# Where the independent dense products stand between the steps of the delta stage's chain

## The chip, the cores and the metric

One core of one Trainium2 chip runs the whole kernel. The metric is the device time of one launch in microseconds. The engines are named as in the profile: PE is TensorE's matmul, PEld its weight loads, DVE VectorE, ACT ScalarE, POOL GpSimd, SP the queue that issues the weight loads from memory.

## What is computed

A sequence of 512 tokens of width 1024 goes through two transformer blocks, in float32. This case is about the first block's mixer, of which the core is:

```python
def first_block(x, ...):
    h = rmsnorm(x, norm_gain[l])
    proj = jnp.einsum('btd,dc->btc', h, w_in[l])
    (dn_q, dn_k, dn_v, dn_z, dn_b, dn_a, df_q, df_k, df_v, df_z) = jnp.split(proj, COL_OFFSETS, axis=-1)
    o_dn = gated_deltanet_group(dn_q, dn_k, dn_v, dn_z, dn_b, dn_a, ...)
    o_df = diff_attention_group(df_q, df_k, df_v, df_z, ...)
    x = x + jnp.einsum('btc,cd->btd', jnp.concatenate([o_dn, o_df], axis=-1), w_out[l])

def gated_delta_rule(q, k, v, g, beta):          # chunks of 64 tokens, 4 heads of 128
    m = jnp.where(strict, jnp.einsum('bhncd,bhnsd->bhncs', k_beta, kc) * decay, 0.0)
    lmat = m + jnp.eye(CHUNK, dtype=m.dtype)
    sol = lax.linalg.triangular_solve(lmat, rhs, left_side=True, lower=True, unit_diagonal=True)
    u, w = sol[..., :dv], sol[..., dv:]
    def step(state, inp):
        v_new = u_i - jnp.einsum('bhcd,bhdv->bhcv', w_i, state)
        ...
```

The second block (two feed-forward parts, retention, sparse attention) follows it and is most of the kernel.

## The kernel before

**Products in three parts.** A float32 product of a weight block and an activation is made of three faster ones: each operand is split into a high part (`w_hi`, `x_hi`) and the rest (`w_lo`, `x_lo`), and `mm3` issues hi\*hi, lo\*hi and hi\*lo into one accumulator. ACT makes `w_hi` of a loaded block (L814), POOL makes `w_lo` (L2544); a ring of four blocks is in flight.

**The delta stage.** The 512 tokens are worked in four parts of 128 tokens (two chunks of 64 each), n = 0 to 3, one after the other. In each, PE issues a chain in which nearly every step needs a result that DVE or ACT has brought out of PSUM. Each step of four heads is one call of `four`:

- the head of a part: `gcb` (L2186, the decays transposed), `N0` and `A0` (`qkv` by `qkv`), then `U0` (L2192, a transpose of `Tm`, in the profile `dn_inv`), which waits for a chain of DVE steps from L1545 to L1559 with ACT's exponentials L1072 to L1074 in it;
- the inverse by doubling, l = 0 to 4. In each level comes `Z` (`dn_inv_t` by `dn_join` or `dn_join_b`), which waits for DVE's subtraction L1582 of the level before; for l > 0 the transpose `Tt` (L2200); then `dU` (`dn_y` by `dn_inv`), which waits for ACT's copy of `Z` (L1079) and DVE's copy of `Tt` (L1575). Behind `dU` stand the transposes `kt` (l = 0, L2207) and `vt` (l = 1, L2209);
- `u` and `wT`, then for each of the two chunks `wS` (with the state), and `dS` and `o`, which wait for DVE's L1606.

**Points.** Between these steps PE's program, and ACT's and DVE's, call `aside()`: 18 points for each part, numbered through from -2. Part n has the points 18n to 18n+17; its points 18n and 18n+1 stand between `A0` and `U0`, 18n+2 between `U0` and the first `Z`, 18n+3+2l between `Z`/`Tt` and `dU` of level l, 18n+4+2l between `dU` of level l and the next `Z` (or `u`), 18n+13 behind `wT`, and 18n+14 to 18n+17 behind `wS`, `dS`, `wS` and `o`/`dS`. As 18 is even, the odd points of a level always lie between `Z` and `dU` and the even ones between `dU` and `Z`.

At a point PE issues first **dense units**: the products of the projections that the chain doesn't need (`ASIDE_DENSE`: the attention's queries, keys, values and the gates). A unit is one `mm3`, three products with 512 columns; 8 units make a block of weights, 32 the values `dv`. `dense_points()` gives each of the 160 units its point, from the counts in `STRETCHES` and the weights in `SHARE`. Then come sums of squares for normalisations (`hn`, `ho`, in the profile `square,const`), at points that follow from where a dense result ends (`norm_point`, `dense_done`) or from `HO_POINT`. From point 36 on (n = 2 and 3) the even points also hold the steps of the attention: scores `S` (`dqk`), `PT` (L2165, transposes of `score`) and `PV` (`prob_t` by `dv`). ACT and DVE do their parts of these at the same points of their own programs: ACT's `aside()` takes, in this order, the copy `PTs`, the rsqrt pairs L851/L853 of a norm, the evacuation of a finished dense result (L1008), the split of the next weights (L814), squares (L827, L834), and at odd points the exponentials L1051.

**PSUM banks.** `_p = (5 + _delta % 3, 1)`: every step of the chain and every `hn` or `ho` takes the next of the three banks 5, 6 and 7 in PE's order, and `begin(key)` waits until the step that had the bank before has been evacuated.

Of the kernel before, what the change touches and what calls it, by code (L numbers as in the profile page):

```python
# [230 lines left out]
def aside_units():  # L231

    return [(key, u) for key in ASIDE_DENSE for u in range(32 if key[0] == "dv" else 8)]


def dense_points():

    units, points = aside_units(), []
    for count, first, last in STRETCHES:
        share = [SHARE[p % POINTS] for p in range(first, last + 1)]  # L240
        for t in range(count):
            p = first + next(i for i in range(len(share)) if sum(share[:i + 1]) * count > t * sum(share))
            if points and units[len(points)][1] == 0:
                p = max(p, points[-1] + 1)
            points.append(max([p] + points[-1:]))
    assert len(points) == len(units)
    return points


ASIDE_UNITS = aside_units()  # L250
DENSE_POINTS = dense_points()


# [2423 lines left out]
```

## Time and profile before

| | us |
|---|---|
| median of 3 runs (lowest, highest) | 2032.47 (2032.17, 2033.34) |
| the profiled execution's own time | 2034.1 |
| its span in the profile | 2032.3 |
| PE busy in the span | 1990.3 (98%) |
| the delta stage, from the first `gcb` (109.58) to the last `PV` (354.44) | 245 |

The span counts from the first to the last instruction on the engines; the execution's own time is 1.8 us longer. A group's "idle before" is the time in which its engine did nothing just ahead of it. In a timeline the start of a row is what to go by on PE: successive products overlap, and their ends are modelled.

### The profile page before, as it was taken

What the parts mean: (1) busy time and instruction counts of PE and PEld (TensorE: products, weight loads), DVE (VectorE), ACT (ScalarE), POOL (GpSimd) and SP (SyncE); (2) the same over time, 40 slices, a digit from 0 to 9 for tenths busy, and PEclk for the clock granted to TensorE, in tenths of its full rate; (3) what the DMA queues carried; (4) which work ended last, traced back from release to release, by engine and by line L of the source; (5) the groups of instructions that cost most, each with busy time, mean ns of one, the idle gap of its engine ahead of it and who ended that gap; (6) DMA issues with size and microseconds to landing.
All of it is one profiled execution on the core that took longest, in us unless ns stands there. A gap on an engine that the chain in (4) does not pass through costs nothing.

```text
span 2032.3 us, 30372 instructions
## 1 busy us (share of the span) xinstructions
PE 1990.3 (98%) x11366; PEld 1701.6 (84%) x11366; DVE 865.1 (43%) x1502; ACT 736.1 (36%) x1116; POOL 937.8 (46%) x1220
## 2 busy tenths in 40 slices
PE   7999999999999999999999999999999999999998
PEld 6688777799999999688888888888888888888887
DVE  7754675822222224995442334333334452222112
ACT  5543454432222224534444232333333332222222
POOL 5432212544444565543332545454444664555564
PEclk9999999999999999999999999999999999999999
DMA  5211101222222233221111322222222222223232
GB/s 187 83 56 49 42 32 34 72 93 91 89 89 93 95 102 104 73 94 63 63 63 42 110 82 90 73 89 83 78 83 73 94 94 93 93 93 99 98 104 83
DMA packets 49754, 168.68 MB, mean 83 GB/s; under 512 B 6400, under 2 KB 8576, under 8 KB 49664
## 3 DMA queue, kind: packets, MB, share of 16 engines
q1 hardware_dynamic: 46192, 161.37, 23.8%
q10 hardware_dynamic: 3472, 6.03, 0.9%
q8 instruction: 66, 1.08, 0.2%
q14 instruction: 24, 0.20, 0.0%
HBM read 165.29 MB, written 2.10 MB: 82 GB/s over the span
## 4 chain that ended last, share of the span: by engine, by line
PE 90%; DVE 7%; ACT 2%; issue 1%; DMA 1%; ACTq 0%; DVEq 0%
PE slot L2028 88%; DVE ix_score L1850 1%; DVE square L1785 1%; DVE x_lo L1803 0%; DVE xt L1795 0%; DVE dqk L1358 0%; DMA ix_rot<-rotations 0%; PE slot L2463 0%; DMA h<-x_t 0%; PE slot L2200 0%; PE slot L2165 0%; DVE aq L1788 0%; DVE ak L1788 0%; DVE ix_score L1833 0%; DVE qkv L1408 0%
## 5 line engine op out<-in xcount | busy, mean ns | idle before, releaser
L2544 POOL TENSOR_TENSOR w_lo<-w_raw,w_hi 128x256 fp32r<-128x256 f32 x1216 | 937.6, 804 | 1084.0 <-ACT w_hi L814 831.8
L2028 PE MATMUL slot<-x_hi,w_hi 128*128 128x264 f32 (+1 forms) x1864 | 642.7, 345 | 0.1
L2028 PE MATMUL slot<-x_hi,w_lo 128*128 128x264 f32 (+1 forms) x1864 | 629.5, 338 | 0.0
L2028 PE MATMUL slot<-x_lo,w_hi 128*128 128x264 f32 (+1 forms) x1864 | 627.5, 337 | 0.0
L2028 PEld LDWEIGHTS slot<-x_hi,w_hi 128*128 128x128 f32 x1864 | 350.9, 188 | 46.9 <-issue 7.6
L2028 PEld LDWEIGHTS slot<-x_lo,w_hi 128*128 128x128 f32 x1864 | 350.2, 188 | 39.0
L2028 PEld LDWEIGHTS slot<-x_hi,w_lo 128*128 128x128 f32 x1864 | 351.0, 188 | 37.6 <-issue 1.4
L814 ACT ACTIVATE w_hi<-w_raw 128x1024 fp32r<-128x1024 f32 x216 | 226.4, 1054 | 321.7 <-PE slot L2028 312.8
L2028 PE MATMUL slot<-f_hi,w_hi 128*128 128x264 f32 (+2 forms) x550 | 173.6, 316 | 0.0
L2028 PE MATMUL slot<-f_hi,w_lo 128*128 128x264 f32 (+2 forms) x550 | 173.3, 315 | 0.0
L2028 PE MATMUL slot<-f_lo,w_hi 128*128 128x264 f32 (+2 forms) x550 | 172.9, 314 | 0.0
L1697 DVE TENSOR_TENSOR xt<-slot,rs 128x528 f32<-128x528 f32 (+1 forms) x44 | 30.8, 700 | 218.2 <-PE slot L2028 218.2
L2028 PEld LDWEIGHTS slot<-f_lo,w_hi 128*128 128x128 f32 x550 | 103.5, 188 | 7.1
L2028 PEld LDWEIGHTS slot<-f_hi,w_hi 128*128 128x128 f32 x550 | 103.5, 188 | 7.0
L2028 PEld LDWEIGHTS slot<-f_hi,w_lo 128*128 128x128 f32 x550 | 103.4, 188 | 6.5
L2028 PE MATMUL slot<-w_hi,x_hi 128*128 128x512 f32 (+1 forms) x288 | 103.1, 358 | 4.2 <-DVE ak L1788 4.2
L895 ACT ACTIVATE f_hi<-xt 128x528 f32 (+3 forms) x44 | 28.1, 639 | 216.9 <-DVE xt L1700 216.9
L2028 PE MATMUL slot<-w_hi,x_lo 128*128 128x512 f32 (+1 forms) x288 | 98.9, 343 | 0.0
L2028 PE MATMUL slot<-w_lo,x_hi 128*128 128x512 f32 (+1 forms) x288 | 98.8, 343 | 0.0
L1723 DVE SCALAR_TENSOR_TENSOR h<-slot,h 128x528 f32<-128x528 f32 (+2 forms) x17 | 11.3, 668 | 192.7 <-PE slot L2028 192.7
L883 ACT ACTIVATE w_hi<-w_raw 128x1024 fp32r<-128x1024 f32 x88 | 91.9, 1045 | 0.0
L2028 PE MATMUL slot<-mixed_hi,w_hi 128*128 128x512 f32 x168 | 69.6, 414 | 11.4 <-POOL w_lo L2544 9.5
(342 smaller groups left out, 2819.9 us busy)
## 6 DMA issues: line engine op xcount, KB each, us to landing
w_raw<-weights SPq DMA_DIRECT2D x304, 512.0 KB, 3.2
h<-x_t ACTq DMA_DIRECT2D x4, 512.0 KB, 6.2
dec<-decays ACTq DMA_DIRECT2D x4, 264.0 KB, 3.3
const<-consts SPq DMA_DIRECT2D x1, 576.0 KB, 6.5
at_rot<-rotations ACTq DMA_DIRECT2D x1, 528.0 KB, 5.3
ix_rot<-rotations ACTq DMA_DIRECT2D x1, 528.0 KB, 6.8
rt_rot<-rotations ACTq DMA_DIRECT2D x1, 528.0 KB, 3.7
out<-h SPq DMA_DIRECT2D x2, 256.0 KB, 2.3
```

The source lines that it names most:

```text
L814: nc.scalar.activation(w_hi[b % RING][:], w_raw[b % RING][:], ACT.Copy).then_inc(s_hi, 1)
L883: nc.scalar.activation(w_hi[b % RING][:], w_raw[b % RING][:], ACT.Copy).then_inc(s_hi, 1)
L895: nc.scalar.activation(f_hi[:, g * 2 + (first + j), c0:TT], xt[j][:, c0:TT], ACT.Copy).then_inc(s_xhi, 1)
L1697: nc.vector.tensor_tensor(oo, psu, nn, ALU.mult).then_inc(evac_in(up, g)[0], 1)
L1723: V.sig(nc.vector.scalar_tensor_tensor(hh, src, 0.5, hh, ALU.mult, ALU.add), *evac_at(key))
L1785: V.own(nc.vector.tensor_tensor(other[rows], other[rows], tab(1)[rows], ALU.mult))
L1850: ins = nc.vector.scalar_tensor_tensor(score[n - 1][:, 0:w], relu[s % 2][:, a, 0:w], iw[:, n, 2 * j + a:2 * j + a + 1], before, ALU.mult, ...
L2028: return nc.tensor.matmul(out, lhsT, rhs, start=start, stop=stop)
L2544: nc.gpsimd.tensor_tensor(w_lo[j][:, piece], w_raw[j][:, piece], w_hi[j][:, piece].bitcast(F32), ALU.subtract).then_inc(s_lo, 1)
```

## The change

Two lines in `dense_points()`: a unit whose turn falls on an even point greater than 0 is given the odd point before it.

```diff
         for t in range(count):
             p = first + next(i for i in range(len(share)) if sum(share[:i + 1]) * count > t * sum(share))
+            if p > 0 and p % 2 == 0:
+                p -= 1
             if points and units[len(points)][1] == 0:
                 p = max(p, points[-1] + 1)
             points.append(max([p] + points[-1:]))
```

The two lines behind it are as before: the first unit of a result goes at least one point behind the last unit of the result ahead of it, and no unit goes ahead of its predecessor. So a few units stay on even points: one each at 4, 8 and 12, two at 0, 16 and 32, five at 36 and four at 52. The number of units is the same, and so is every step of the chain, every operand and every DMA. Since `norm_point` and `dense_done` are computed from the same table, some sums, rsqrts, evacuations and weight splits come a point earlier too. In units at the points of the four parts, before and after:

```
n=0, points  0..17: 2 4 1 1 2 2 3 1 2 2 3 1 2 2 2 3 1 4   ->  2 5 0 3 1 4 0 3 1 4 0 3 1 3 0 4 2 5
n=1, points 18..35: 3 2 2 1 3 1 3 1 2 2 2 2 2 2 2 3 2 1   ->  0 4 0 4 0 4 0 3 0 4 0 4 0 2 2 5 0 1
n=2, points 36..53: 5 2 1 2 2 2 2 2 2 2 2 2 2 1 2 1 4 2   ->  5 3 0 4 0 4 0 4 0 4 0 4 0 3 0 1 4 4
n=3, points 54..71: 2 3 1 2 2 1 3 1 3 1 3 1 3 1 2 3 2 0   ->  0 4 0 4 0 4 0 4 0 4 0 4 0 3 0 5 0 0
```

The first place is a level of the inverse in part n = 1, in PE's program. In it `dn_y,dn_inv` is `dU`, `dn_inv_t,dn_join` the `Z` of the next level, L2200 its transpose `Tt`, and each three rows of `w_` and `x_` are one dense unit. Before:

```order
L2028 MATMUL slot<-dn_y,dn_inv 128x128 x4
L2028 MATMUL slot<-w_hi,x_hi 128x512
L2028 MATMUL slot<-w_hi,x_lo 128x512
L2028 MATMUL slot<-w_lo,x_hi 128x512
L2028 MATMUL slot<-w_hi,x_hi 128x512
L2028 MATMUL slot<-w_hi,x_lo 128x512
L2028 MATMUL slot<-w_lo,x_hi 128x512
L2028 MATMUL slot<-dn_inv_t,dn_join 128x128 x4
```

The same place of the changed program, with the lines 2 higher:

```order
L2030 MATMUL slot<-w_lo,x_hi 128x512
L2030 MATMUL slot<-dn_y,dn_inv 128x128 x4
L2030 MATMUL slot<-dn_inv_t,dn_join 128x128 x4
L2202 MATMUL slot<-const,dn_inv_t 128x128 x4
L2030 MATMUL slot<-w_hi,x_hi 128x512
L2030 MATMUL slot<-w_hi,x_lo 128x512
L2030 MATMUL slot<-w_lo,x_hi 128x512
```

The two units between `dU` and the next `Z` now stand ahead of `dU`, behind the level's transpose.

The second place is the head of part n = 1 on PE: L2192 is `U0`, `dn_inv_t,dn_join` the first `Z`. Before:

```order
L2192 MATMUL slot<-const,dn_inv 128x128 x4
L2028 MATMUL slot<-w_hi,x_hi 128x512
L2028 MATMUL slot<-w_hi,x_lo 128x512
L2028 MATMUL slot<-w_lo,x_hi 128x512
L2028 MATMUL slot<-w_hi,x_hi 128x512
L2028 MATMUL slot<-w_hi,x_lo 128x512
L2028 MATMUL slot<-w_lo,x_hi 128x512
L2028 MATMUL slot<-dn_inv_t,dn_join 128x128 x4
```

And in the changed program:

```order
L2030 MATMUL slot<-w_hi,x_lo 128x512
L2030 MATMUL slot<-w_lo,x_hi 128x512
L2194 MATMUL slot<-const,dn_inv 128x128 x4
L2030 MATMUL slot<-dn_inv_t,dn_join 128x128 x4
L2030 MATMUL slot<-w_hi,x_hi 128x512
```

Between `gcb` and the first `Z` of this part stand 4 units now instead of 7: three have gone to the point ahead of `gcb` or behind `Z`.

The third place is level 0 of part n = 2 on PE: `square,const` are sums of squares (`ho1` of the finished part, `hn13` of the attention's keys), L2207 is `kt`, `dqk` are scores, L2165 transposed probabilities. Before:

```order
L2028 MATMUL slot<-square,const 128x512
L2028 MATMUL slot<-dn_y,dn_inv 128x128 x4
L2207 MATMUL slot<-const,qkv 128x128 x4
L2028 MATMUL slot<-x_hi,w_hi 128x512
L2028 MATMUL slot<-x_hi,w_lo 128x512
L2028 MATMUL slot<-x_lo,w_hi 128x512
L2028 MATMUL slot<-x_hi,w_hi 128x512
L2028 MATMUL slot<-x_hi,w_lo 128x512
L2028 MATMUL slot<-x_lo,w_hi 128x512
L2028 MATMUL slot<-square,const 128x512
L2028 MATMUL slot<-dqk 128x384 x2
L2165 MATMUL slot<-const,score 128x128
```

And in the changed program:

```order
L2030 MATMUL slot<-square,const 128x512 x2
L2030 MATMUL slot<-dn_y,dn_inv 128x128 x4
L2209 MATMUL slot<-const,qkv 128x128 x4
L2030 MATMUL slot<-dqk 128x384 x2
L2167 MATMUL slot<-const,score 128x128
```

The sum `hn13` stands ahead of `dU` now, beside `ho1`. With the rotation of banks this gives `kt` the bank that `hn13` had, which ACT's L851 frees; before, `kt` had the bank of `Z`.

## Rows read from the trace of the kernel before

**Rows 1.** The page: busy time of the engines, granted clock, ACT's weight split.

```profile
PE 1990.3 (98%) x11366; PEld 1701.6 (84%) x11366; DVE 865.1 (43%) x1502; ACT 736.1 (36%) x1116; POOL 937.8 (46%) x1220
PEclk9999999999999999999999999999999999999999
...
L814 ACT ACTIVATE w_hi<-w_raw 128x1024 fp32r<-128x1024 f32 x216 | 226.4, 1054 | 321.7 <-PE slot L2028 312.8
```

**Rows 2.** The page: the chain that ended last, by engine.

```profile
PE 90%; DVE 7%; ACT 2%; issue 1%; DMA 1%; ACTq 0%; DVEq 0%
```

**Rows 3.** Windows of the four parts: busy time by engine, granted clock.

```profile
109.00:161.40 52.40, 51.36 (x307) 42.64 (x306) 26.42 (x40) 17.69 (x28) 18.70 (x24) 1.00 0.18 62
161.40:211.90 50.50, 49.53 (x311) 42.73 (x310) 23.34 (x37) 17.20 (x24) 12.24 (x16) 1.00 0.15 52
211.90:284.70 72.80, 70.28 (x405) 53.85 (x404) 48.09 (x122) 38.72 (x80) 14.71 (x20) 0.98 0.11 37
284.70:364.00 79.30, 73.38 (x427) 55.59 (x426) 53.85 (x131) 41.99 (x87) 15.52 (x20) 0.98 0.10 34
```

**Rows 4.** Timeline, part n = 1, level 3: start us, us, engine, operation.

```profile
182.80 0.48 PE L2028 MATMUL slot<-w_hi,x_hi 128*128 128x512 f32 x1
183.08 0.69 DVE L1575 COPY dn_inv<-slot 128x512 f32<-128x512 f32 x1 [2.47 <-PE slot L2200]
183.87 1.13 PE L2028 MATMUL slot<-dn_y,dn_inv 128*128 128x128 f32 x8
184.75 0.48 PE L2028 MATMUL slot<-w_hi,x_hi 128*128 128x512 f32 x1
185.04 0.69 DVE L1582 TENSOR_TENSOR dn_inv_t<-dn_inv_t,slot 128x512 f32<-128x512 f32 x1 [0.67 <-PE slot L2028]
186.23 1.05 PE L2028 MATMUL slot<-dn_inv_t,dn_join_b 128*128 128x128 f32 x8
188.94 1.05 PE L2028 MATMUL slot<-dn_y,dn_inv 128*128 128x128 f32 x8
189.75 0.47 PE L2028 MATMUL slot<-w_hi,x_hi 128*128 128x512 f32 x1
```

**Rows 5.** Timeline, the head of part n = 1.

```profile
161.39 0.60 PE L2186 MATMUL slot<-const,dn_y 128*128 128x128 f32 x4
161.82 1.95 PE L2028 MATMUL slot<-qkv 128*128 128x128 f32 x16
167.07 0.60 PE L2192 MATMUL slot<-const,dn_inv 128*128 128x128 f32 x4
169.00 0.68 DVE L1570 COPY dn_inv_t<-slot 128x512 f32<-128x512 f32 x1
169.79 1.13 PE L2028 MATMUL slot<-dn_inv_t,dn_join 128*128 128x128 f32 x8 [0.72 <-DVE dn_qg L1567]
```

**Rows 6.** Timeline, part n = 2, level 0: the stall and what follows.

```profile
222.93 1.28 ACT L841 ACT_TABLE_LOAD   x1
225.48 0.58 ACT L1008 ACTIVATE dqk<-slot 128x512 f32<-128x512 f32 x1
227.43 0.59 ACT L1079 ACTIVATE dn_y<-slot 128x512 f32<-128x512 f32 x1
228.07 2.05 PE L2028 MATMUL slot<-dn_y,dn_inv 128*128 128x128 f32 x8 [1.97 <-ACT dn_y L1079]
229.91 1.06 PE L2207 MATMUL slot<-const,qkv 128*128 128x128 f32 x4
232.52 1.02 PE L2028 MATMUL slot<-square,const 128*128 128x512 f32 x2
```

**Rows 7.** Timeline, the head of part n = 3.

```profile
288.39 0.63 ACT L1072 ACTIVATE dn_join<-dn_join 128x512 f32<-128x512 f32 x1 [2.66 <-DVE dn_join L1549]
290.08 1.13 PE L2028 MATMUL slot<-square,const 128*128 128x512 f32 x2 [1.59 <-ACT dn_qg L1074]
```

**Rows 8.** Timeline, part n = 3, level 2.

```profile
317.56 1.13 PE L2028 MATMUL slot<-dn_y,dn_inv 128*128 128x128 f32 x8 [0.60 <-ACT rs L851]
```

## The prediction, made before the changed kernel ran

> **What bounds the kernel now.** I read the page first: PE is busy for 98% of the span, at full clock in all of its slices [rows 1], and the chain that ended last runs over PE for 90% [rows 2]. PE issues in order, so in the delta stage a microsecond in which it has nothing to do is a microsecond of the time; what DVE and ACT take matters only where PE waits for them. The windows of the four parts show how little it waits: PE lacks 1.0 us in parts n = 0 and 1, 2.5 in n = 2, 5.9 in n = 3, of which most is the stage's end [rows 3]. DVE has work for less than half of parts 0 and 1 and for two thirds of 2 and 3, where the attention's steps stand at the even points. So the dense units are cover: they don't hasten anything, they fill what the chain leaves. The question is only whether they stand where the chain is late.
>
> **How late the chain is.** The timeline of one level gives all that is needed [rows 4]. One unit takes about 0.72 us (two from 184.75 to 186.23, 1.48 with the entry). Odd side: `Tt` gives way to the next row at 182.80, DVE's copy starts 0.28 later, takes 0.69, and `dU` starts at 183.87, 1.07 us behind `Tt`. With one unit in between PE loses 1.07 - 0.72 = 0.35, and `dU` itself, after a wait, gives way after 0.88 us instead of 0.81 (188.94 to 189.75). A level with one unit at its odd point so loses about 0.4 us; with two or more nothing. Even side: `dU` gives way at 184.75, DVE's L1582 runs from 185.04 to 185.73, and with the 0.1 us that `dU` took after DVE's copy on the odd side the next `Z` can start at 185.83: 1.08 us behind `dU`. The two units there hid it.
>
> **What the change takes and gives, point by point.** Work on PE is the same; only idle time changes.
>
> Parts 0 and 1, even points, nothing of the attention there yet. No unit left between `dU` and the next step at points 10, 26, 28 and 30: 1.08 + 0.07 = 1.15 us each. At 34, between `wS` and `o`, L1606 is a DVE operation of the same size; I take 1.15 again. Where `kt` or `vt` stands behind `dU` (6, 22, 24), its four transposes hide about 0.4 (a `gcb` of the same form takes 0.43, 161.39 to 161.82 [rows 5]): 0.75 each. At 8 and 12 one unit stays: 0.4 each. Together 5.75 + 2.25 + 0.8 = 8.8 us. At point 2 a sum hides all but 0.15.
>
> The head of part 1. `gcb` starts at 161.39, `Z` at 169.79, just behind DVE's copy of `U0` (169.00 to 169.68) [rows 5]: the 8.4 us are DVE's chain, and PE still waited 0.72 of them with seven units inside. Four are left, so PE is idle for 3 x 0.72 = 2.15 us more. The head of part 2 keeps its eight units, part 0 its seven.
>
> The head of part 3. The sum `hn11` waits 1.59 us for ACT's exponentials, which free its bank [rows 7]. Two units move from behind to ahead of `gcb`; DVE's L1545 there was late for its own queue, so the later `gcb` doesn't delay it, and that alone costs nothing. But the evacuation of `dqk7` (0.6 by its like in [rows 6]), a weight split (1.05 [rows 1]) and a square (about 0.6) now stand in ACT's queue ahead of the exponentials that begin at 288.39; I have `hn11` start 1.0 us later, of which PE gets 0.4 back behind it: 0.6.
>
> The third place (points 37 to 40). Before, `dU` waited 1.97 us for ACT's copy of `Z` at 227.43, which stood behind a table load, an rsqrt pair, the evacuation of `dqk5` at 225.48, a split and a square [rows 6]. These last three now come a point earlier, in a gap of ACT's, and PE has two units and a sum more ahead of `dU`, so that this wait goes. A new one comes: `kt` takes the bank of `hn13`, freed by an L851 behind exponentials which wait for DVE's reduction behind a norm. My estimate from the queue: the three rows that come earlier let the table load start at 224.1 instead of 222.93; load and rsqrt pair end at 226.75, DVE's norm and reduction take 2.3 behind them, exponentials 1.0, L851 0.7. That is 230.8 for `kt`, 1.8 us idle. The scores behind it then start at 231.3, where before they started at 232.52 + 0.95 = 233.5: 2.2 us gained, 0.2 lost again in the next level, where DVE is the later one. Net -2.0. Without the new wait it would be -3.8, with a clock that falls again (below) -0.2.
>
> Other even points of parts 2 and 3 cost nothing: scores, `PT` and `PV` of 1.0 to 2.1 us stand there, against the 1.08 that are needed. If they didn't hide it, each of the eight levels would cost up to 1.15.
>
> Odd points and point 16 that had one unit and now have two or more: 3, 7, 11, 16, 23, 25, 49, 59, 63, 65, 67, eleven at 0.4, and 61, where `dU` waited 0.60 for an rsqrt [rows 8] and 0.7 goes: 5.1 us gained.
>
> Sum: 8.8 + 0.15 + 2.15 + 0.6 - 2.0 - 5.1 = +4.6 us.
>
> **The clock.** The 1.97 us of idle time were followed by products at the lower of TensorE's two clocks (granted 0.98 over the part [rows 3]): `dU` took 1.84 us up to `kt` at 229.91 instead of 0.88, `kt` and two units 2.61 instead of 1.8: 1.8 us lost. Waits of 1.59 [rows 7] and 0.72 [rows 5] were followed by none. The change makes two longer ones: in the head of part 1 PE is idle for 2.15 + 0.72 = 2.9 us, in that of part 3 for 1.59 + 1.4 (the units gone) less `hn11`'s later start counted already, about 2.6. I take a fall behind each, 3.6 us. Bounds: none, and three with the one at `kt` (1.8, between 1.59 and 1.97).
>
> The Trainium skill's page "TensorE: Matmul & The Clock Gate", section "A second HAM failure mode: psum-queue depth-cycling", tells of a kernel in which frequent short idles between groups of matmuls made the clock fall and rise again and again; no row here shows it, since the short waits of parts 0 and 1 left the granted clock at 1.00 [rows 3]. By that page the new waits of every level could be enough, which is the fourth rival below.
>
> So the forecast is 4.6 + 3.6 = +8.2 us. On the profiled execution's own 2034.1 us that is 2042.3; this execution was 1.6 above the median of the runs, and on 2032.47 the forecast is **2040.7 us**, +0.40%. What a measurement of this kernel can tell from no change is about 0.2%, 4.1 us.
>
> **Rivals.** *The clock holds* behind all waits: +4.6, 2037.1 us. For it: behind the waits of 0.72 and 1.59 us the first product took 1.13 us, as behind a short wait, and only behind 1.97 us 2.05 [rows 4 to 7]; against it: the new ones are longer than the one that did it.
>
> *A third fall*, behind `kt`: 8.2 + 1.8 = +10.0, 2042.5 us. It hangs on 0.2 us of idle time.
>
> *Grouping itself pays, and the kernel is not slower.* The stage has 26 fewer groups of units (44 instead of 70 between chain steps). If entering one cost PE time that the chain steps don't give back, fewer would be a gain. The rows show 1.48 for two units, 0.31 to 0.32 for a group's first product against 0.23 for the others, but the chain step ahead gives way 0.08 sooner (0.81, against 0.89 before another chain step), so I take nothing. At 0.08 it would be 2.1 us, 2038.6; it decides from 8.2 - 4.1 = 4.1 us, 0.16 us a group, and at 0.2 the time would be 2035.5, no change. That is more than twice what the rows allow.
>
> *The clock falls in the levels too.* Five uncovered waits of 1.15 us at 1.8 us each: +9, 2049.7 us. For it only that they come close together, 5.5 us apart; against it a granted clock of 1.00 in parts 0 and 1 and waits of up to 1.59 without a fall.
>
> **How the numbers follow.** Forecast (two falls) 0.42; clock holds 0.17; third fall 0.17; grouping pays 0.09; clock falls in the levels 0.06; a wait that I don't see, either way, 0.09. The range takes in the clock holding with group entries at 0.08 (2037.1 - 2.1 = 2035.0), and above it three falls with 3 us of waits unseen (2045.5); outside are the fourth rival and part of the last case. Slower by over 0.2% (above 2036.5): the forecast, the third and fourth cases, most of the clock holding, half of the grouping, together 0.80; within 0.2% 0.15; faster 0.05, only from the unseen.
>
> **What the changed profile would show.** DVE's L1582 as releaser of PE with 0.8 us shown (the idle time counts from the end of `dU`'s record) at four places in parts 0 and 1, and L1606 once; a wait of 2.5 to 3 us for DVE's L1567 or L1570 ahead of the first `Z` of part 1 and a PEclk below 1.00 in that part, where it was 1.00; the 1.97 us behind L1079 gone and one of about 1.8 for an ACT L851 ahead of L2209; `hn11` waiting over 2 us; the window of part 1 about 8 to 9 us longer, that of part 2 about 2 shorter. After the stage, nothing: the same work on the same PE, later by the sum. The prediction fails if DVE answers `dU` sooner than in 1.08 us, if ACT frees `kt`'s bank in time, or if the clock behaves otherwise than behind the one wait that I can go by.

## The result, and the profile after

The changed kernel takes 2042.1 us (median of 5 runs, 2040.57 to 2042.25), the kernel before 2032.17 in the same comparison (2031.42 to 2033.34). The ratio is 1.0046, with a 95% interval of 1.0034 to 1.0058: 9.4 us slower, between 6.9 and 11.8. The forecast was 2040.7. All line numbers of the changed kernel are two higher than in the listing above.

The profiled execution took 2040.57 us, its span is 2038.8, 6.5 more than before. The first view is the windows of the four parts, cut at the `gcb` products that begin them and at the last `PV` (window, length; busy us and count of PE, PEld, DVE, ACT, POOL; granted clock; DMA share, GB/s). They answer to [rows 3].

```profile
109.04:164.25 55.21, 53.17 (x312) 44.25 (x311) 26.63 (x40) 17.77 (x26) 17.44 (x23) 1.00 0.20 68
164.25:223.39 59.14, 51.00 (x302) 43.51 (x301) 24.86 (x37) 17.09 (x24) 12.09 (x16) 0.94 0.11 36
223.39:295.49 72.10, 69.59 (x412) 54.58 (x411) 48.79 (x126) 38.69 (x80) 15.35 (x20) 1.00 0.11 37
295.49:361.93 66.44, 63.06 (x397) 50.98 (x395) 47.04 (x118) 34.14 (x76) 15.02 (x20) 1.00 0.10 33
```

The same cuts of before lie at 109.58, 161.39, 211.94, 284.71 and 354.44, which gives 51.81, 50.55, 72.77 and 69.73 us. The four parts together grew from 244.86 to 252.89, by 8.0 us; the remaining -1.5 of the span lies outside them (the first `gcb` came 0.54 sooner, and what follows the stage took 1.0 less, likely because before's profile has a fall of the granted clock there, which the last section shows, and this one has none). The two profiled executions also lie on different sides of their medians, before's 1.9 above and this one 1.5 below, so that they differ by less than the comparison's 9.4. The parts no longer hold the same number of units: 41, 33, 40 and 32, in place of 38, 36, 38 and 34. With 0.70 us a unit taken off (what each further one adds to a group: four take 2.87 us, two 1.48), what is left, idle time and time at the lower clock, grew by 1.3 us in part 0 and 10.7 in part 1, and fell by 2.1 and 1.9 in parts 2 and 3. So nearly all of the loss is in part 1, the only one whose granted clock fell.

The waits of PE between 109 and 375 us say where (line waited for: us in total, times, longest).

```profile
PE slot L2030 <- DVE dn_qg L1569: 4.1, 1, 4.1
PE slot L2030 <- issue: 3.8, 7, 0.8
PE slot L2030 <- ACT dn_qg L1076: 2.8, 2, 2.2
...
PE slot L2209 <- ACT rs L853: 1.3, 1, 1.3
...
PE slot L2030 <- DVE xt L1608: 0.9, 1, 0.9
PE slot L2030 <- DVE dn_inv_t L1584: 0.8, 1, 0.8
```

The first is the head of part 1, the only one much longer than forecast (2.5 to 3). Six of the seven under "issue" (0.39 at points 6, 22 and 24, 0.82 or 0.83 at 10, 26 and 28) and those for L1608 (point 34) and L1584 (point 30) are the uncovered even points. L1076 is `hn11` at the head of part 3, with 2.21 us in place of 1.59 [rows 7]. The 1.97 us behind ACT's copy of `Z` [rows 6] are gone, and `kt` (L2209) waits 1.28 for an L853. Two waits that before didn't have, 0.33 and 0.41 us for DVE's scores (L1520), stand at transposed probabilities of part 2.

An uncovered level, point 26, in the timeline: `dU` has no unit behind it, and `Z` starts 1.88 us after it. With a unit behind it a `dU` that hadn't waited gives way after 0.81 [rows 4]. The view puts the 0.82 down to "issue", because DVE's row was done just before; by its size and its place it is the wait for L1584.

```profile
192.47 1.05 PE L2030 MATMUL slot<-dn_y,dn_inv 128*128 128x128 f32 x8
194.35 1.13 PE L2030 MATMUL slot<-dn_inv_t,dn_join_b 128*128 128x128 f32 x8 [0.82 <-issue]
```

The head of part 1, against [rows 5]:

```profile
164.25 0.60 PE L2188 MATMUL slot<-const,dn_y 128*128 128x128 f32 x4
...
168.07 1.05 ACT L816 ACTIVATE w_hi<-w_raw 128x1024 fp32r<-128x1024 f32 x1
...
169.20 3.69 POOL L2546 TENSOR_TENSOR w_lo<-w_raw,w_hi 128x256 fp32r<-128x256 f32 x4 [8.89 <-ACT w_hi L816]
169.27 1.22 DVE L1562 TENSOR_TENSOR dn_join<-dn_n,const 128x512 f32<-128x512 f32 x1
...
170.41 1.21 DVE L1564 TENSOR_TENSOR dn_decay<-dn_decay,const 128x512 f32<-128x512 f32 x1
171.72 0.69 DVE L1567 TENSOR_TENSOR dn_attn<-slot,dn_decay 128x512 f32<-128x512 f32 x1
172.33 1.10 DVE L1569 TENSOR_TENSOR dn_qg<-qkv,dn_qg 128x512 f32<-128x512 f32 x1
174.14 2.05 PE L2030 MATMUL slot<-dn_inv_t,dn_join 128*128 128x128 f32 x8 [4.08 <-DVE dn_qg L1569]
...
176.83 0.63 PE L2030 MATMUL slot<-w_lo,x_hi 128*128 128x512 f32 x1
```

Two things stand here. From `gcb` to `Z` it is 9.89 us, not the 8.40 of before, because three rows of DVE's chain took 1.22, 1.21 and 1.10 us; before, each took 0.68 or 0.69. They lie beside POOL's low half of a weight split, which began 4.95 us behind `gcb`, just ahead of the first of the three; before it began 6.38 behind `gcb` (167.77), when the first two were done. And the granted clock fell during the wait of 4.08 us, and behind it PE ran at the lower level: the dense products show 0.63 where they otherwise show 0.39, and four units took from 175.84 to 180.18, 4.34 us in place of 2.87.

### The profile page after: what moved, and what is told of

It is laid out like the page before. It is cut to its first block, busy times and chain, and to the rows that moved or that the text cites. A ratio compares the mean times of both kernels' runs of the same rounds, so it can differ in the third digit from the quotient of the medians.

```text
span 2038.8 us, 30372 instructions
## 1 busy us (share of the span) xinstructions
PE 1989.7 (98%) x11366; PEld 1704.8 (84%) x11366; DVE 865.2 (42%) x1502; ACT 736.1 (36%) x1116; POOL 936.1 (46%) x1220
## 4 chain that ended last, share of the span: by engine, by line
PE 89%; DVE 7%; ACT 2%; issue 1%; DMA 1%; ACTq 0%; DVEq 0%
PE slot L2030 88%; DVE ix_score L1852 1%; DVE square L1787 1%; DVE x_lo L1805 0%; DVE xt L1797 0%; DMA h<-x_t 0%; PE slot L2202 0%; PE slot L2167 0%; PE slot L2465 0%; ACT rs L853 0%; DVE aq L1790 0%; DVE ak L1790 0%; DVE ix_score L1835 0%; DMA w_raw<-weights 0%; DVE qkv L1410 0%
```

## The experiments

Each kernel is the changed one or the one before with one edit; the diff says against which. "Stage" is the sum of the four parts' windows. Before it is 244.86 us, after 252.89. Microseconds of the comparisons are the ratio's, on 2032.

**Parts 2 and 3 alone, and parts 0 and 1 alone.** Against the changed kernel:

```diff
-            if p > 0 and p % 2 == 0:
+            if p > 36 and p % 2 == 0:
```

> The regrouping acts only in parts 2 and 3 (points 37 and later); parts 0 and 1 keep the order of before. Theory (the loss is made where an even point loses all its cover between two products of the chain, and parts 2 and 3 have few such points, while the third place gets its stall of 1.97 us removed and the odd points a second unit): part 2 is 2.1 us and part 3 1.9 us shorter in the trace of after, so about 2028.2 against a before of 2032.2, and gcb of part 3 follows gcb of part 2 about 2 us sooner than before. Rival (grouping the products costs the same everywhere, the loss in parts 0 and 1 being only its share): half of the loss, 2037. Rival (the gain of parts 2 and 3 came only because parts 0 and 1 had handed units over, 14 ahead): within 0.2% of before, 2032.

Measured: 2031.33 us (11 runs), ratio 0.9993 (0.9984 to 1.0002), -1.4 us: not to be told from before. The windows of parts 2 and 3:

```profile
212.65:284.78 72.13, 69.59 (x412) 54.59 (x410) 48.77 (x126) 38.70 (x80) 15.38 (x20) 1.00 0.11 37
284.78:351.22 66.44, 63.06 (x397) 50.98 (x395) 47.05 (x118) 34.13 (x76) 15.00 (x20) 1.00 0.10 33
```

```diff
-            if p > 0 and p % 2 == 0:
+            if 0 < p < 36 and p % 2 == 0:
```

> The complement: the regrouping acts only in parts 0 and 1 (points 2 to 35); from point 37 on the order of before. Theory: all of the loss of part 0 (1.3 us) and part 1 (10.7 us) stays and the gain of parts 2 and 3 (4.0 us) goes: before plus 12 to 14, 2044 to 2046. Together with the run that regroups parts 2 and 3 alone it should add up to the whole change. Rival (the same cost everywhere): 2037. In the trace the head of part 1 should show the wait of about 4 us ahead of Z and a granted clock below 1.00 as after the whole change did.

Measured: 2044.84 us, ratio 1.0058 (1.0043 to 1.0074), +11.8. Its parts 1 and 2:

```profile
164.89:224.10 59.21, 51.07 (x303) 43.57 (x302) 24.88 (x37) 17.09 (x24) 12.10 (x16) 0.94 0.11 36
224.10:296.80 72.70, 70.20 (x406) 53.57 (x405) 48.05 (x122) 38.74 (x80) 14.73 (x20) 0.98 0.11 37
```

The stage is 3.95 us shorter than before in the one, 11.98 longer in the other, together +8.03, which is what the whole change shows. So the two halves add up and nothing hangs on units handed from one to the other. By the comparison the first half gained 1.4 us, not 4. The interval reaches to -3.3, so the -4 was too much; why, the fourth experiment shows.

**The head of part 1 left as it was.**

```diff
-            if p > 0 and p % 2 == 0:
+            if p > 0 and p % 2 == 0 and p not in (18, 20):
```

> The whole change, but points 18 and 20 (the head of part 1, the products ahead of the first Z and behind it) keep their units. Theory (the head of part 1 costs three things there: 2.15 us of lost cover, the fall of the granted clock that follows the wait of 4.1 us, 2.3 us in the trace of after, and 1.5 us by which VectorE's rows were longer): after less 2.2 to 6, 2036 to 2040, with the wait ahead of the first Z of part 1 back near 1.9 us or less and the clock at 1.00 in part 1. If the long rows of VectorE do not hang on PE's order they stay at 1.1 to 1.2 us and 1.5 us of this is not regained. Rival (the clock falls in part 1 whatever stands at the head, by the thinned levels): only 2.2 regained, the clock stays below 1.00 in part 1.

Measured: 2036.84 us, ratio 1.0021 (1.0012 to 1.0030), +4.3: 5.1 us of the 9.4 are gone with the units of these two points left in place, three of them ahead of the first `Z` instead of ahead of `gcb`. Part 1 is 4.8 us longer than before, not 8.6, at full clock:

```profile
162.89:218.26 55.37, 50.58 (x312) 43.24 (x311) 23.40 (x37) 17.20 (x24) 12.21 (x16) 1.00 0.14 46
```

Its list of waits has 0.7 us for L1569 in place of 4.1, and DVE's three rows are back at 0.68 or 0.69. The thinned levels alone bring no fall of the clock, which settles the rival named there.

**The head of part 1 alone.** Against the kernel before:

```diff
+            if p in (18, 20):
+                p -= 1
```

> The order of before, but the three units of points 18 and 20 go to the odd points ahead of them, and nothing else is changed: the head of part 1 alone. Theory (this place pays three prices by itself: lost cover 2.15, VectorE's three rows of the chain beside GpSimd's half of a weight split 1.5, and a fall of the granted clock behind the wait of 4.1 us, 1.5 to 2.3): before plus 5.1 to 6, 2037 to 2038, and in the trace the wait ahead of Z is 4.1 us and the granted clock of part 1 0.94 to 0.97. Rival (the clock's fall needed the thinned levels around it too): before plus 3.7, clock 1.00. Rival (the rows were long only because the group of five units ahead shifted the split against the chain, which does not happen here): wait of 2.6 us, before plus 2.2 to 4.

Measured: 2037.96 us, ratio 1.0022 (1.0013 to 1.0032), +4.5. The wait, DVE's first row beside POOL, and parts 1 and 2:

```profile
PE slot L2030 <- DVE dn_qg L1569: 4.1, 1, 4.1
```

```profile
168.43 1.22 DVE L1562 TENSOR_TENSOR dn_join<-dn_n,const 128x512 f32<-128x512 f32 x1
```

```profile
163.41:218.00 54.59, 50.27 (x302) 42.95 (x301) 24.85 (x37) 17.08 (x24) 12.10 (x16) 0.94 0.12 39
218.00:289.11 71.11, 68.59 (x405) 52.30 (x404) 47.99 (x122) 38.71 (x80) 14.71 (x20) 1.00 0.11 38
```

Parts 0 and 1 are 2.03 and 4.04 us longer, 6.1 together: the 2.15 of cover, 1.5 of longer rows and 2.2 of clock add up to 5.9. So the head makes all three by itself; the levels around it aren't needed. Part 2 is 1.7 us shorter than in the profile of before, since no fall of the clock came there (next experiment); the whole stage is 4.4 longer, which fits the comparison's 4.5.

**Three levels alone.** Against the kernel before:

```diff
+            if p in (26, 28, 30):
+                p -= 1
```

> The order of before, but the units of points 26, 28 and 30 alone go to the odd point ahead. Theory (a level whose only cover is taken away waits for VectorE's weights and scores, and the units do not get cheaper in a group): three levels of 1.07 to 1.15 us more, before plus 3.2 to 3.5, 2035.6; the granted clock stays at 1.00 there, the waits being 0.4 to 0.9 us each. Rival (grouping pays 0.16 us a group): before plus 0.5 or less. Rival (the clock falls in thinned levels): over before plus 6.

Measured: 2035.01 us, ratio 1.0013 (1.0004 to 1.0022), +2.6. Parts 1 and 2:

```profile
161.21:214.59 53.38, 50.10 (x311) 43.04 (x310) 23.39 (x37) 17.20 (x24) 12.21 (x16) 1.00 0.14 49
214.59:285.73 71.14, 68.62 (x406) 52.29 (x404) 48.01 (x122) 38.74 (x80) 14.74 (x20) 1.00 0.12 38
```

Part 1 is 2.83 us longer: three levels at 1.07, less the 0.4 of point 25, which had one unit and now has more. The groups of units here are larger and fewer, and none of it is given back, so grouping doesn't pay. The clock stays at 1.00. The second row is the surprise. Nothing of part 2 was touched, PE waits 2.0 us for ACT's copy of `Z` as before, and yet the clock did not fall, and the part took 71.14 us against 72.77. The run above (71.11) shows the same. So the fall behind that wait comes in some executions only, and costs 1.6 us when it does. The profile of before was one that had it. That accounts for the first experiment: of its 3.95 us, 1.6 is a fall that two of the four profiles with this wait don't have, and the 2.3 that are left lie inside the interval. How often it comes in executions that weren't profiled, no run shows.

**The wait filled.** Against the changed kernel, behind `U` of the first level of part 1:

```diff
+                if n == 1:
+                    for _ in range(18):
+                        mm(psum[2][:, 0:T], x_hi[:, 0, M:M + P], x_hi[:, 0, TQ], True, True)
```

> The changed kernel with 18 products of 128x512 more, on values that nobody reads, behind U at the first level of part 1, where the trace of after shows TensorE waiting 4.08 us ahead of Z and then a granted clock below 1.00. Work is added, none taken away: 18 products at 0.24 us are 4.3 us, just what the wait is long. Theory (the wait is the cause of the clock's fall, and the fall costs 2.3 us): the wait is gone, the clock stays at 1.00 in part 1, and the kernel is 1 to 3 us faster than after, 2039 to 2041, though it does more. Rival (the fall comes from the thinned levels of part 1 as a whole, or is no matter of this wait): the clock still falls and the time is that of after, 2042, or 0.5 more.

Measured: 2040.09 us, ratio 1.0044 (1.0029 to 1.0059), +8.9. Part 1:

```profile
164.59:221.50 56.91, 52.83 (x321) 44.86 (x320) 24.91 (x37) 17.09 (x24) 12.14 (x16) 1.00 0.11 38
```

Part 1 is 2.23 us shorter than after the change although 18 products were added, with DVE's rows as long as after the change (1.22, 1.23, 1.13). The clock stayed at 1.00. So PE's being idle there is what brings the fall, and 2.2 us is its price in this profile. The times can't show it: the two ratios are 0.5 us apart and their intervals overlap. The windows of one profile each carry the verdict.

**The weight split moved away from DVE's rows.** Against the changed kernel:

```diff
-                w_split(BLOCK[ASIDE_DENSE[0]] + aside_blocks(p + 1) + RING - 1)
+                w_split(BLOCK[ASIDE_DENSE[0]] + aside_blocks(19 if p in (19, 20) else p + 1) + RING - 1)
```

> The changed kernel, but the split of the weight block that ScalarE and GpSimd begin in points 19 and 20 (the head of part 1) is begun at point 21, so that GpSimd's half does not lie beside VectorE's three rows of the chain. Theory (in the trace of after these rows took 1.22, 1.21 and 1.10 us in place of 0.68 because GpSimd wrote the low half of the weights at the same time): the rows are back at 0.68 to 0.69, the wait ahead of the first Z of part 1 is 2.6 us in place of 4.1, and the kernel is 1.5 us faster, or 3.8 if the clock then holds. Rival (the rows are long for another reason, their place in the order or their operands): they stay at 1.1 to 1.2 and the time is 2042; if the later split is late for its products a new wait of over 0.5 us stands ahead of them.

Measured: 2039.95 us, ratio 1.0041 (1.0026 to 1.0057), +8.3. The timeline of the head, and the window of part 1:

```profile
169.79 0.68 DVE L1562 TENSOR_TENSOR dn_join<-dn_n,const 128x512 f32<-128x512 f32 x1
...
170.40 0.69 DVE L1564 TENSOR_TENSOR dn_decay<-dn_decay,const 128x512 f32<-128x512 f32 x1
...
171.79 0.68 DVE L1569 TENSOR_TENSOR dn_qg<-qkv,dn_qg 128x512 f32<-128x512 f32 x1
...
173.18 1.13 PE L2030 MATMUL slot<-dn_inv_t,dn_join 128*128 128x128 f32 x8 [2.59 <-DVE dn_qg L1569]
```

```profile
164.78:221.70 56.92, 50.26 (x303) 42.73 (x302) 23.38 (x37) 17.20 (x24) 11.20 (x16) 0.97 0.11 38
```

The rows are back at 0.68, and the wait is 1.49 us shorter. The fall still came behind 2.59 us, but smaller: 56.92 is 2.22 less than after, of which 1.49 are the rows and 0.7 the clock. No new wait stands ahead of the products of that block. By the ratios it is 1.1 us, inside the intervals; here too the windows decide.

**The sum `hn13` one point later.** Against the changed kernel:

```diff
-    p = dense_done(("dqk", i)) + 1
+    p = dense_done(("dqk", i)) + (2 if i == 5 else 1)
```

> The changed kernel with one point moved: the sum of squares of the sixth normalised head is read one point later, so that ScalarE's root for the normalisation ahead of kt does not stand at the same place. Theory (the wait of 1.28 us at kt in part 2 hangs on ScalarE's root, which the sum's place decides): kt no longer waits, 1.3 us less than after, 2040.8. Rival (the wait moves back to dU or on to the next product, as before the change, where TensorE waited 1.97 us behind the bank): same as after within 0.7 us, or 0.7 more.

Measured: 2041.01 us, ratio 1.0049 (1.0034 to 1.0065), +10.0, not to be told from the changed kernel's. The wait and part 2:

```profile
PE slot L2030 <- ACT rs L853: 1.1, 1, 1.1
```

```profile
223.48:295.14 71.66, 69.69 (x412) 54.40 (x411) 48.30 (x126) 38.81 (x80) 15.59 (x20) 1.00 0.11 37
```

`kt` no longer waits, but 1.1 us of it came back at another product for the same ACT line, and part 2 won 0.44 us. Both theories named a part of it; the bank was the reason of `kt`'s wait, not of the lateness of ACT. This execution had the wait of 4.1 us at the head of part 1 too, with part 1 at 58.43 us in place of 59.14: the same wait, a fall by 0.7 us smaller.

**A version that keeps cover everywhere.** The regrouping for p > 36 only, and, for parts 0 and 1, one unit each moved to the odd points 3, 7, 11, 23 and 25, which had a single one. No level is emptied by it.

```diff
     assert len(points) == len(units)
+    points[points.index(4)] = 3
+    for p in (6, 10, 22, 24):
+        points[len(points) - 1 - points[::-1].index(p)] = p + 1
```

> The regrouping in parts 2 and 3 alone, and in parts 0 and 1 five single units moved: each odd point that had one unit gets a second (one from point 4 to 3, the last of 6, 10, 22 and 24 to the odd point behind), so that no level is left without cover. Theory (a level pays for lost cover 0.8 to 1.1 us only when its last unit goes, and an odd point gains about 0.4 us from a second unit): 1.5 to 2 us below the run that regroups parts 2 and 3 alone, 2029.5, 3 us below before. Rival (levels 6, 10, 22 and 24 lose as much with one unit left as the odd points gain): as that run, 2031.3.

Measured: 2029.28 us (11 runs), ratio 0.9987 (0.9978 to 0.9996), -2.6: faster than before. Parts 0 and 1:

```profile
109.46:160.48 51.02, 50.09 (x303) 42.45 (x302) 26.23 (x40) 17.43 (x26) 18.18 (x23) 1.00 0.20 65
160.48:210.30 49.82, 49.10 (x311) 42.92 (x310) 23.38 (x37) 17.19 (x24) 12.21 (x16) 1.00 0.15 52
```

They are 0.76 and 0.74 us shorter than with parts 2 and 3 regrouped alone: 0.30 for each of the five units.

**Two sums moved on top of it.** `hn13` one point later as above, then `hn11` two points later, then both:

```diff
-    p = dense_done(("dqk", i)) + 1
+    p = dense_done(("dqk", i)) + (2 if i == 5 else 1)
```

> The version with parts 2 and 3 regrouped and the five single units of parts 0 and 1 moved, plus the sum of the sixth normalised head one point later. Theory (with the whole change that move took 0.44 us off part 2, since the wait at kt went but 1.1 us came back ahead of dU): the same here, 2028.9, not to be told from 2029.3 by the clock on the wall; in the trace part 2 is 71.7 us in place of 72.1. Rival (the wait of 1.97 us of before comes back): 0.7 us slower.

```diff
-    p = dense_done(("dqk", i)) + 1
+    p = dense_done(("dqk", i)) + (3 if i == 3 else 1)
```

> The version with parts 2 and 3 regrouped and the five single units moved, plus the sum of the fourth normalised head read two points later, so that it no longer stands at the head of part 3 where TensorE waits 2.21 us for ScalarE to empty its bank. Theory (that sum is what waits for the bank, and the scores and the four units behind it need another one): the wait goes or shrinks to the time at which the next product needs ScalarE, 1 to 2 us faster than 2029.3. Rival (the next product needs the same copy or is bound by the chain's Z, whose scores wait for VectorE): the wait only changes its name, 2029.3 within 0.5.

```diff
-    p = dense_done(("dqk", i)) + 1
+    p = dense_done(("dqk", i)) + {3: 3, 5: 2}.get(i, 1)
```

> Both moved sums together, on top of parts 2 and 3 regrouped and the five single units moved. Each took 0.44 us off in the trace, one in part 2 and one in part 3. Theory (they lie at different places and add up): part 2 at 71.6 us and part 3 at 66.0, 0.9 us less than without either, 2027.2 to 2027.7. Rival (they share ScalarE's queue around the turn from part 2 to part 3 and do not add up): the better of the two alone, 2027.6 to 2028. Against the kernel before 5 to 6 us faster by the comparisons of the last two, 4 by that of the version without either.

Measured: 2027.87 (ratio 0.9975, 0.9966 to 0.9984), 2027.59 (0.9974, 0.9964 to 0.9984) and 2027.14 us (0.9975, 0.9966 to 0.9984). With `hn13` alone part 2 is 71.63 us, as expected. With `hn11` alone `hn11`'s wait of 2.21 us is gone, but part 3 fell by 0.42 only, since three waits for DVE, of 0.6, 0.6 and 0.3 us, stand behind it instead: by the window the rival was nearly right. With both, the windows are

```profile
109.57:160.58 51.01, 50.11 (x304) 42.44 (x302) 26.23 (x40) 17.42 (x26) 18.16 (x23) 1.00 0.19 64
160.58:210.39 49.81, 49.09 (x311) 42.90 (x310) 23.39 (x37) 17.19 (x24) 12.21 (x16) 1.00 0.15 52
210.39:282.04 71.65, 69.65 (x411) 54.39 (x410) 48.29 (x126) 38.18 (x79) 15.66 (x20) 1.00 0.11 37
282.04:348.03 65.99, 63.31 (x397) 51.06 (x395) 47.24 (x118) 34.42 (x77) 15.04 (x20) 1.00 0.09 33
```

The stage is 238.46 us, 6.4 less than before in its profile (4.8 without that profile's fall), and the kernel is 5.1 us faster than before (3.3 to 6.9) where the change made it 9.4 slower. The two moves add up in the stage (0.45 and 0.43). The three versions can't be told apart by their times, and their intervals overlap with that of the version without the moves too (0.9978 to 0.9996), so that what a move is worth rests on the windows.

## Why the prediction was right

The time, 2042.1, is 1.4 us above the forecast and inside the range; the stage grew by 8.0 us where the sum had 8.2, between one profile with a fall of the clock in part 2 and one without. The parts of the sum, one by one:

- **Even points without cover.** Forecast 1.15 each; measured 1.07 at points 10, 26, 28 and 30 (`dU` to `Z` 1.88 against 0.81 where a unit stands behind it). All levels of part 1 behind its head, with the gain of two odd points off, cost 4.8 us with the head left alone, forecast 5.3. Part 0: 1.3, forecast 1.25. Right, and shown apart by the three levels alone.
- **Odd points.** Forecast 0.4 for each that gets a second unit. The five of the last versions gave 0.30 each. Right in kind, and a quarter too high in parts 0 and 1. In part 3, by what is left when its head is taken off, the five places gave 2.5 where the sum had 2.3.
- **The head of part 1.** Forecast 2.15 of cover and 1.8 of clock, 3.95. Measured 2.15 + 1.49 + 2.23 = 5.9. This is the step that failed: "the 8.4 us are DVE's chain" took that chain as fixed, but its rows grew by 1.5 us. With three units fewer between `gcb` and the end of their weight block, ACT's split of the next block came 1.4 us sooner against DVE's rows, and POOL's half of it lay beside three of them. The head alone shows it with nothing else changed, and moving the split takes it away. The trace of before could have told: in the heads of parts 0 and 3 the same rows already took 1.13 to 1.23 us beside POOL's split.
- **The third place.** Forecast -2.0, and -0.4 for point 49, which stands in the same part; measured -2.1 for part 2. The stall of 1.97 us is gone, `kt` waits 1.28 where I had 1.8, and `Z` of the second level comes 27.98 us behind `gcb` in place of 29.96. But -2.0 held a saved clock fall, and this was sized on one execution: where no fall comes behind the stall, before's part 2 is 71.1 us, and the change saves 0.4 us there, no more. For the median the term was too favourable.
- **Other even points of parts 2 and 3.** Forecast at nothing; the two new waits for DVE's scores, 0.33 and 0.41 us, show that it wasn't quite nothing.
- **The head of part 3.** Forecast 0.6 and a fall of 1.8. `hn11` came 0.6 us later than its two units fewer would have it, as forecast, behind the evacuation, split and square that were named. Its wait was 2.21 us, forecast 2.6, and no fall came. With its units taken off, part 3 became 1.9 us shorter, where 0.1 longer was forecast; 1.8 of the difference is the fall.
- **The clock.** Forecast two falls, 3.6 us; one came, 2.2 us. Of the rivals, "the clock holds" and "a third fall" did not happen, "the clock falls in the levels" is refuted by the head left alone (eight uncovered places, clock 1.00), and "grouping pays" by the three levels. The Trainium skill's page "TensorE: Matmul & The Clock Gate", section "A second HAM failure mode: psum-queue depth-cycling", tells of a kernel in which frequent short idles make the clock swing; eight of 0.4 to 0.9 us in the run with the head left alone did not. The prediction placed the length from which a wait brings a fall between 1.59 and 1.97 us, by "the one wait that I can go by". There was a second: the fourth window of before shows 0.98 as well [rows 3], for a fall just behind the stage, where no wait is longer than 1.46 us. So in before's trace already no such length divides the waits with a fall from those without.

So the forecast's 8.2 against 8.0 is partly luck: the missed 1.5 us of longer rows and the 0.4 by which the fall was larger took the place of the fall in part 3 that didn't come. It also took the clock of one execution for that of all. (One smaller reading was off: DVE is busy for 26.42 of 52.40 us in part 0 [rows 3], half and not less; no term rests on it.) The side of it, slower, and the place, parts 0 and 1, rested on the even points and the head, and those held.

## What to carry to other kernels

Where independent work covers the gaps of a chain, what counts is the last piece at each gap: here the second unit at a point was worth 0.3 us and the last one 1.07, so spread pieces until none is empty, and don't gather them. When a change shifts work against another engine's queue, ask also what will then lie beside the rows of the critical chain, for a row's time isn't fixed; the same rows elsewhere in the trace of before show what they take in company. And an event of the clock in one profile is a sample: compare the windows of several kernels that leave the place alone before counting its removal as a gain.

## What the runs showed of the hardware

**The clock's fall is not a function of the wait's length.** Behind 4.1 us of idle PE at the head of part 1 the granted clock fell in all four kernels that had it (after; parts 0 and 1 alone; `hn13` moved; the head alone), and cost 2.2 us or, in one, 1.5. Behind 2.59 us it fell in the one profile that had it, and cost 1.5. Behind 1.97 us in part 2 it came in two of four (before; parts 0 and 1 alone) and not in the two others, with the same waits and instructions; with it the part takes 72.7 us, without 71.1. Behind 2.21 us at the head of part 3 it came in none of eight. Behind the stage PE waits 1.17 or 1.18, 0.28, and 1.46 or 1.47 us in every profile, and there it came in five of fourteen, in before as follows:

```profile
361.25:364.66 3.41, 3.41 (x10) 2.67 (x9) 1.55 (x4) 3.14 (x5) 0.00 (x0) 0.50 0.02 5
```

What PE did before the wait is not the same at these places, and no run here tells which part of it decides. What a fall costs goes with how much PE works while it lasts. After the change it began 1.9 us ahead of `Z` and held for 4.92 us of PE's work, which cost 2.2; with `hn13` moved it began 0.5 behind `Z` and held for 3.43, which cost 1.5. The two stretches:

```profile
174.14:179.06 4.92, 4.92 (x16) 4.24 (x17) 0.49 (x1) 0.60 (x1) 0.00 (x0) 0.50 0.29 99
```

```profile
175.40:178.83 3.43, 3.43 (x12) 2.91 (x12) 0.02 (x1) 0.60 (x1) 0.00 (x0) 0.50 0.31 119
```

The Trainium skill's page "TensorE: Matmul & The Clock Gate", section "What's actually happening", says that the number of matmuls that run at the lower clock from a kernel's start differs from run to run of the same kernel. No run here was read for that; that a later fall comes or doesn't in the same instructions, these pairs show.

**DVE beside POOL.** Rows of 128x512 f32 with both inputs in SBUF took 1.10 to 1.22 us beside POOL's low half of a split and 0.68 without it; the row between them, which reads one input from PSUM (`dn_attn<-slot`, L1567 after the change), took 0.69 beside it too. The Trainium skill's page "SBUF — State Buffer", section "Who interferes with whom", says that a DVE instruction with two SBUF inputs contends with a GpSimd one that reads SBUF; the rows after the change agree. Before, however, the same `dn_qg` row lay beside the same POOL operation (POOL from 167.77 for 3.80 us, the row at 168.40) and took 0.68. What tells the two cases apart is where in POOL's work the row begins. The split is four instructions; the one that was running, and the row, before, and then after:

```profile
167.77 0.74 POOL L2544 TENSOR_TENSOR w_lo<-w_raw,w_hi 128x256 fp32r<-128x256 f32 x1 [7.99 <-ACT w_hi L814]
168.40 0.68 DVE L1567 TENSOR_TENSOR dn_qg<-qkv,dn_qg 128x512 f32<-128x512 f32 x1
```

```profile
172.16 0.72 POOL L2546 TENSOR_TENSOR w_lo<-w_raw,w_hi 128x256 fp32r<-128x256 f32 x1
```

Before, POOL's instruction ended at 168.51 and the row at 169.08, 0.57 later; after, they ended at 172.88 and 173.43, 0.55 apart (the row had begun at 172.33). All fourteen traces say the same. Between 100 and 357 us, 165 TENSOR_TENSOR rows of DVE, 128x512, with both inputs in SBUF began while an instruction of POOL was running: the 144 that had more than 0.14 us of it left ended 0.55 us behind its end, each of them, and took 0.69 to 1.24 us; the other 21 took 0.68. The 437 such rows that began while POOL ran nothing took 0.67 to 0.69, and so did 231 with an input in PSUM that began beside POOL. So a row's time here is 0.68, or what is left of POOL's instruction and 0.55 more, if that is longer. In the head of part 3 the trace of before has it as well:

```profile
291.79 1.22 DVE L1560 TENSOR_TENSOR dn_join<-dn_n,const 128x512 f32<-128x512 f32 x1
```
